# A hybrid SSD, attention and mixture-of-experts layer on one core: SSD decay summed by TensorE, bias split moved to GpSimd, four weight chunks loaded early, the order of the first expert steps changed

## The chip, the core and the metric

One of the cores of a Trainium2 chip runs the whole layer in one launch. The metric is the device time of that launch in microseconds, the median of several runs. Before the change it is 1418.06 us (three runs, 1415.88 to 1419.02).

## What is computed

One layer over 512 tokens of width 1024, batch 1, all in float32. The mixer projects the normed tokens to z, x, B, C, dt (SSD) and q, k, v (differential attention), and `w_out` joins both halves. A mixture of 32 experts follows (top 4 per token), then a gated embedding and a last norm. What the change touches is the decay of the SSD and the experts' biases:

```python
# ssd_chunked, per chunk of 128 tokens
A_cum = jnp.cumsum(A, axis=-1)                       # A = a * dt, the log decay of a step
seg = A_cum[..., :, None] - A_cum[..., None, :]
Lmat = jnp.where(causal, jnp.exp(jnp.where(causal, seg, 0.0)), 0.0)
CB = jnp.einsum('bclgn,bcsgn->bgcls', Cm, Bm)
y_diag = jnp.einsum('bgcls,bgrcls,bcsgrp->bclgrp', CB, Lmat, X)
...
# moe_ffn, per expert
hu = xb @ w_up[e] + b_up[e]
gate = jnp.minimum(hu[..., ::2], SWIGLU_LIMIT)
up = jnp.clip(hu[..., 1::2], -SWIGLU_LIMIT, SWIGLU_LIMIT)
act = (up + 1.0) * gate * jax.nn.sigmoid(SWIGLU_ALPHA * gate)
return act @ w_down[e] + b_down[e]
```

## The kernel before, in words

Each engine has its own program in the source (SyncE issues the weight loads, GpSimd the gathers and scatters), and semaphores join them. Instructions of one engine run in the order written, so what stands behind a wait waits too.

**Input and attention** (to about 170 us). `w_in` arrives in 12 chunks of 1 MB and is split into a high and a low part (`split_in`); TensorE projects in three passes, with the attention of 16 units (4 query blocks of 128 tokens, 4 heads) woven in.

**SSD and output projection** (about 170 to 294 us). Four chunks of 128 tokens. TensorE runs, for chunk c, `ssd_turn(c)` (turns x and B of the chunk to token rows, C·B, and 16 small matmuls of a broadcast step column with a triangle of ones, which give the running sum of the decay to every row), later `ssd_sum(c)` (the sums with the decay, the state and the next state) and `turn_y(c)`. Between them stand matmuls that need none of it: the four z projections (`project(G_Z + j)`), the turns of the attention output (`turn_o`), and the halves `mix(j, h)` of the output projection. VectorE's `ssd_decay(c)` subtracts the running sum by head (L1768, eight instructions a chunk), ScalarE exponentiates (`exp_seg`, L872), VectorE masks and multiplies (L1775, L1784) and so lets `ssd_sum(c)` go. `ssd_rows` and `norm_y` gate and norm the chunk's rows, `add_mixed` adds a finished half to the residual, `norm_rows(1, j)` norms token tile j for the experts (L1575), and ScalarE's `norm_mixed(j)` gives it the sum of squares (L738) and the root (L743). TensorE's `turn_rows(1, j)` waits for the normed tile.

**Biases.** The 32 rows of `b_up` and `b_down` are loaded three times, into partitions 0 to 95 of ring slots 9 and 10. Each float32 bias becomes a sum of three bfloat16 pieces in `bias_tab`: ScalarE copies (L907), VectorE subtracts the copy (L1844), ScalarE copies the rest twice (L914), VectorE subtracts again (L1852), ScalarE copies (L920, which counts `bias_ready`). A one-hot matmul adds an expert's bias from there. Before, the chain is spread over chunks 1 to 3 of the SSD.

**Experts** (from about 295 us). 16 pairs of steps, one expert a step. A step takes the first 64, 96 or 128 tokens of its expert (SMALL, MIDDLE, LARGE); the second step of a pair is always SMALL, the first is what `FIRST_OF_PAIR` says. Experts are sorted by load and `PEELED_RANKS` says which rank goes to the first five pairs. A step's weights are 8 up chunks and 4 down chunks of 1 MB in a ring of 12 slots, which is one expert: SyncE loads the chunk of the next expert when TensorE has used that of the last one (`up_used`, `down_used`). GpSimd gathers the tokens of a step with an indirect DMA (L685) and scatters its results (L695). `make_gates`, `count_extra`, `extra_tables` and `finish_tables` on VectorE, in steps 0 to 3, prepare steps for overfull experts; in this run there are none.

**Tail.** The gate of the embedding, the sum over an expert's rows and the last norm, from about 1330 us.

```python
FIRST_OF_PAIR = [MIDDLE, LARGE, SMALL, LARGE, SMALL] + [MIDDLE] * (PAIRS - PEELED)   # L95
PEELED_RANKS = [0, 1, PAIRS - SMALL_PAIRS, 2, PAIRS - SMALL_PAIRS + 1]               # L98
```

Of the kernel before, what the change touches and what calls it, by code (L numbers as in the profile page):

```python
# [13 lines left out]
ALU = mybir.AluOpType  # L14
ACT = mybir.ActivationFunctionType
AX = mybir.AxisListType.X

P = 128
# [37 lines left out]
def hybrid_ssd_diffattn_moe_ple_kernel(  # L56
# [11 lines left out]
    NG = 2  # L68
# [59 lines left out]
    with ctx:  # L128
# [6 lines left out]
        def sem(name):  # L135
            return ctx.enter_context(nc.semaphore(name))
# [132 lines left out]
        vt_flat = vt[:, :, :].rearrange("p a b -> p (a b)")  # L269
        zs_flat = zs[:, :, :].rearrange("p a b -> p (a b)")  # L270
# [85 lines left out]
        seg_ready = sem("seg_ready")  # L356
# [115 lines left out]
        def _(sp):  # L472
# [195 lines left out]


# [53 lines left out]
        def _(act):  # L723
# [152 lines left out]
            def norm_y(c):  # L876
                act.wait_ge(y_gated, c + 1)
                if c >= 1:
                    act.wait_ge(y_root, c)
                for q in range(NG):  # L880
                    ins = nc.scalar.activation(ysq[:, q * half:(q + 1) * half], yrow[:, q * half:(q + 1) * half],
                                               ACT.Square, accum_out=ssq[:, 16 + q:17 + q])
                    ins.then_inc(y_squared, 1)
                act.wait_ge(y_mean, c + 1)
                nc.scalar.activation(rstd[:, 16:16 + NG], ssq[:, 16:16 + NG], ACT.Sqrt).then_inc(y_root, 1)

            copy_group(G_Z)
            split_out(0)
            square_o(NT - 1)
# [3 lines left out]
            exp_seg(0)  # L893
# [10 lines left out]

            act.wait_ge(bias_rows_loaded, 16 * 2 * PIECES)
            act.wait_ge(attended, UNITS)
            nc.scalar.activation(bias_tab, bias_rows[0:PIECES * E, :], ACT.Copy).then_inc(bias_piece, 1)  # L907
# [3 lines left out]
            act.wait_ge(bias_rest, 1)  # L911
            for q in range(1, PIECES):
                rows = slice(q * E, (q + 1) * E)
                nc.scalar.activation(bias_tab[rows, :], bias_rows[rows, :], ACT.Copy).then_inc(bias_piece, 1)  # L914
# [3 lines left out]
            act.wait_ge(bias_rest, 2)  # L918
            rows = slice((PIECES - 1) * E, PIECES * E)
            nc.scalar.activation(bias_tab[rows, :], bias_rows[rows, :], ACT.Copy).then_inc(bias_ready, 1)  # L920
# [147 lines left out]
        def _(pe):  # L1068
# [136 lines left out]
            def ssd_turn(c):  # L1205

                tok = slice(c * P, (c + 1) * P)
                if c == 0:
                    pe.wait_ge(conv_silu, 2)
                    pe.wait_ge(cum_exp, 1)  # L1210
                    pe.wait_ge(expd, 2 * UNITS)
                else:

                    pe.wait_ge(ssd_read, c)
                    pe.wait_ge(seg_ready, c)
# [8 lines left out]
                for h in range(NH):  # L1224
                    last = mm(ps[:, 4 + h // HG, (h % HG) * P:(h % HG + 1) * P],
                              dts[:, 6, c * NH + h:c * NH + h + 1].to_broadcast([P, P]), upper[:], start=True, stop=True)
                last.then_inc(ssd_turned, 1)

            def ssd_sum(c):

                tok = slice(c * P, (c + 1) * P)
                pe.wait_ge(decay_ready, c + 1)
                if c >= 1:
                    pe.wait_ge(y_gated, c)
                else:
                    pe.wait_ge(o_copied, NT)
# [299 lines left out]
        def _(dve):  # L1536
# [140 lines left out]
            link(v.tensor_scalar(dts[:, 11, :], d[8], -1.0, None, ALU.mult))  # L1677
# [59 lines left out]

            s0_inv = dts[:, 2, 0:UNITS]
            link(v.reciprocal(s0_inv, s0_tab))
            dve.wait_ge(o_squared, UNITS)  # L1740
            for _ in range(2):
                link(v.tensor_tensor(o_sum[:], o_sum[:], s0_inv, ALU.mult))
            v.tensor_scalar(o_sum[:], o_sum[:], 1.0 / VH, SUBLN_EPS, ALU.mult, ALU.add).then_inc(o_mean, 1)
            split_out(0)

# [18 lines left out]

            def ssd_decay(c):
                dve.wait_ge(ssd_turned, c + 1)
                for h in range(NH):
                    ins = v.tensor_scalar(seg[:, h, :], ps[:, 4 + h // HG, (h % HG) * P:(h % HG + 1) * P],  # L1768
                                          dts[:, 11, c * NH + h:c * NH + h + 1], 0.0, ALU.add, ALU.min)
                    if h < NH - 1:  # L1770
                        link(ins)
                ins.then_inc(seg_ready, 1)
                link(v.tensor_copy(xs_tok, ps[:, 2, :]))
                link(v.tensor_copy(b_tok, ps[:, 3, 0:NG * NS]))
                v.tensor_tensor(cb_mask, ps[:, 3, NG * NS:].rearrange("p (q l) -> p q l", q=NG),  # L1775
                                upper[:].unsqueeze(1).to_broadcast([P, NG, P]), ALU.mult).then_inc(ssd_read, 1)
# [3 lines left out]
                link(v.tensor_tensor(by_head(xdec), by_head(xdt), heads(hcol(9, c)), ALU.mult))  # L1780
                dve.wait_ge(ssd_read, c + 1)
                dve.wait_ge(seg_exp, c + 1)
# [40 lines left out]

            ssd_decay(0)
            dve.wait_ge(o_root, 1)
# [7 lines left out]
            split_o(1)  # L1833
            ssd_decay(1)
            split_out(1)
            split_o(2)
            split_o(3)
            ssd_rows(1)
# [4 lines left out]
            dve.wait_ge(bias_piece, 1)  # L1843
            v.tensor_tensor(bias_rows[0:PIECES * E, :], bias_rows[0:PIECES * E, :], bias_tab, ALU.subtract).then_inc(bias_rest, 1)  # L1844
# [5 lines left out]
            rows = slice((PIECES - 1) * E, PIECES * E)  # L1850
            dve.wait_ge(bias_piece, PIECES)
            v.tensor_tensor(bias_rows[rows, :], bias_rows[rows, :], bias_tab[rows, :], ALU.subtract).then_inc(bias_rest, 1)  # L1852
# [374 lines left out]
```

## Time and profile before

| | |
|---|---|
| runs | 1418.06 us median, 1415.88 to 1419.02 |
| the profiled execution | 1415.79 us, of which the span of instructions is 1414.0 us |
| busy over the span | PE 1314.0 us (93%), DVE 472.0 (33%), ACT 265.1 (19%), POOL 101.7 (7%) |
| DMA | 460.11 MB, mean 325 GB/s |
| chain that ended last | PE 62%, DMA 22%, DVE 7%, SyncE's queue 4%, ACT 3% |

PE, DVE, ACT, POOL and SP are TensorE, VectorE, ScalarE, GpSimd and SyncE. The granted clock of TensorE stands as a share of full speed: 1.00 is 2.4 GHz, 0.50 is 1.2 GHz. In the chain, a row is one stretch of the path that ended last: start, duration, what ran. In a timeline a row is a group of instructions: start, busy time, engine, line, operation, output from inputs, and in brackets the idle time in front of it with what ended it.

### The profile page before, as it was taken

The numbers are of one execution on the slowest core, as the hardware profiler recorded it, in microseconds if no ns is written. First come the engines' busy times: TensorE is split into PE (matmuls) and PEld (weight loads), VectorE is DVE, ScalarE is ACT, GpSimd is POOL, SyncE is SP. The second block draws the span as 40 slices with busy tenths as digits, with TensorE's granted clock in tenths as the row PEclk, the third lists the DMA queues.
The fourth block names the chain that finished last, engine by engine and source line by source line (L and its number), as shares of the span: only waits on it lengthen the run. The fifth ranks groups of instructions, "written<-read, shape, count | busy, mean of one in ns | idle before, by whom it ended". The sixth has DMA issues, their size and how long they took to land.

```text
span 1414.0 us, 19412 instructions
## 1 busy us (share of the span) xinstructions
PE 1314.0 (93%) x7224; PEld 570.5 (40%) x7224; DVE 472.0 (33%) x1125; ACT 265.1 (19%) x423; POOL 101.7 (7%) x122
## 2 busy tenths in 40 slices
PE   7999988968999999889999999999999999999986
PEld 5777776653333333222232323323222322323365
DVE  4349866766551111111121212111121212111266
ACT  4334553510100100000000101000010100000335
POOL 1000000000100000100000001100000001100000
PEclk9999989987999999999999999999999999999998
DMA  7421104177999999999999999999999999999851
GB/s 213 127 90 51 40 0 138 34 291 287 383 354 415 417 418 417 417 405 417 416 416 417 417 417 418 418 416 416 416 416 417 418 417 416 417 415 410 306 239 60
DMA packets 105067, 460.11 MB, mean 325 GB/s; under 512 B 19153, under 2 KB 27881, under 8 KB 71778
## 3 DMA queue, kind: packets, MB, share of 16 engines
q1 hardware_dynamic: 98304, 442.75, 78.4%
q0 software_dynamic: 6720, 16.80, 3.1%
q8 instruction: 28, 0.46, 0.1%
q14 instruction: 13, 0.11, 0.0%
q10 hardware_dynamic: 2, 0.00, 0.0%
HBM read 449.41 MB, written 14.68 MB: 328 GB/s over the span
## 4 chain that ended last, share of the span: by engine, by line
PE 62%; DMA 22%; DVE 7%; SPq 4%; ACT 3%; issue 2%; DVEq 0%; POOLq 0%; ACTq 0%
PE ps L1394 44%; DMA ring<-in_w_up_dram 19%; PE ps L1115 8%; PE ps L1372 2%; SPq L515 2%; DMA ring<-in_w_down_dram 2%; SPq L507 2%; PE ps L1507 1%; PE ps L1290 1%; PE ps L1284 1%; DVE work L1768 1%; PE ps L1162 1%; DVE xres L2126 1%; PE ps L1238 1%; DMA ring<-in_w_in_dram 1%
## 5 line engine op out<-in xcount | busy, mean ns | idle before, releaser
L1394 PE MATMUL ps<-ring,qkT 128*64 128x512 f32 (+1 forms) x2944 | 587.9, 600 | 35.1 <-DMA ring<-in_w_up_dram 34.7
L1394 PEld LDWEIGHTS ps<-ring,qkT 128*64 128x64 f32 (+1 forms) x2944 | 163.8, 129 | 418.8 <-issue 335.5
L1394 PE MATMUL ps<-ring,xbcT 128*64 128x512 f32 (+1 forms) x1856 | 296.3, 510 | 3.8 <-DMA ring<-in_w_down_dram 3.7
L1925 DVE TENSOR_SCALAR qkT<-ps 128x512 f32<-128x512 f32 (+2 forms) x32 | 26.4, 825 | 511.0 <-PE ps L1394 511.0
L1394 PEld LDWEIGHTS ps<-ring,xbcT 128*64 128x64 f32 (+1 forms) x1856 | 91.1, 125 | 186.6 <-issue 164.7
L695 POOL DMA_INDIRECT y_rows<-zs,scatter_idx x46 | 46.5, 1012 | 869.3 <-ACT zs L957 447.8
L943 ACT ACTIVATE qkT<-ps 128x512 f32<-128x512 f32 (+2 forms) x33 | 23.3, 707 | 360.4 <-PE ps L1372 360.4
L1880 DVE TENSOR_REDUCE slot_tok<-ps 128x1 f32<-128x2 f32 (+1 forms) x34 | 5.5, 160 | 228.3 <-PE ps L1366 228.3
L948 ACT ACTIVATE xbcT<-ps 128x512 f32<-128x512 f32 (+2 forms) x32 | 22.5, 704 | 303.4 <-PE ps L1372 303.4
L685 POOL DMA_INDIRECT zs<-hn_rows,gather_idx x48 | 49.8, 1037 | 361.5 <-issue 323.8
L957 ACT ACTIVATE zs<-ps 128x512 f32<-128x512 f32 (+2 forms) x32 | 22.5, 704 | 271.6 <-PE ps L1394 271.6
L1115 PE MATMUL ps<-h_hi,in_hi 128*128 128x512 f32 x128 | 52.8, 412 | 0.0
L1115 PE MATMUL ps<-h_lo,in_hi 128*128 128x512 f32 x128 | 50.9, 398 | 0.0
L1115 PE MATMUL ps<-h_hi,in_lo 128*128 128x512 f32 x128 | 50.9, 398 | 0.0
L1874 DVE TENSOR_SCALAR vt<-slot_of,pos_tab 128x128 bf16<-128x128 bf16 x196 | 35.1, 250 | 0.1
L1587 DVE TENSOR_TENSOR in_lo<-ring,in_hi 128x2048 fp32r<-128x2048 f32 x12 | 27.4, 2290 | 13.8 <-ACT in_hi L757 13.7
L1115 PE MATMUL ps<-in_hi,h_hi 128*128 128x512 f32 x64 | 27.2, 425 | 4.7 <-DVE in_lo L1587 4.7
L1507 PE MATMUL ps<-gate_hi,gT 128*128 128x512 f32 x96 | 27.4, 408 | 2.4 <-DVE gT L2142 2.4
L1372 PEld LDWEIGHTS ps<-ident,zs 128*128 128x128 f32 x166 | 18.1, 144 | 28.4 <-issue 26.0
L1115 PEld LDWEIGHTS ps<-h_hi,in_hi 128*128 128x128 f32 x128 | 24.5, 192 | 11.7 <-issue 6.8
L1290 PE MATMUL ps<-ring,hT 128*128 128x512 f32 x64 | 28.7, 592 | 0.0
L1372 PE MATMUL ps<-ident,zs 128*128 128x128 f32 x166 | 26.0, 289 | 2.3 <-DMA zs<-hn_rows,gather_idx 2.3
(360 smaller groups left out, 1224.1 us busy)
## 6 DMA issues: line engine op xcount, KB each, us to landing
ring<-in_w_up_dram SPq DMA_DIRECT2D x256, 1024.0 KB, 20.2
ring<-in_w_down_dram SPq DMA_DIRECT2D x128, 1024.0 KB, 24.7
ring<-in_w_in_dram SPq DMA_DIRECT2D x12, 1024.0 KB, 5.7
ring<-y_rows SPq DMA_DIRECT2D x3, 2048.0 KB, 9.7
ring<-in_w_out_dram SPq DMA_DIRECT2D x4, 1024.0 KB, 4.9
ring<-in_w_ple_gate_dram SPq DMA_DIRECT2D x4, 1024.0 KB, 9.4
xres<-in_x_dram SPq DMA_DIRECT2D x4, 512.0 KB, 5.0
hn_rows<-work SPq DMA_DIRECT2D x4, 512.0 KB, 2.7
```

Source lines behind the costliest of these rows:

```text
L507: sp.dma_start(ring[:, k, :], w_up[0, e, k * P:(k + 1) * P, :] if isinstance(e, int) else w_up[0, bass.ds(e, 1), k * P:(k + 1) * P, :].rea ...
L515: sp.dma_start(ring[:, DOWN_SLOT + c, :].rearrange("p (f n) -> p f n", f=2), src.rearrange("(f p) n -> p f n", p=P)).then_inc(down_loaded[ ...
L685: nc.gpsimd.indirect_dma_start(xg[:, g.at:g.at + g.width], None, hn_rows.rearrange("t (a n) -> (t a) n", n=g.width), bass.IndirectOffsetOn ...
L695: nc.gpsimd.indirect_dma_start(y_rows.rearrange("t (a n) -> (t a) n", n=g.width), bass.IndirectOffsetOnAxis(ap=scatter_idx[2 if odd else q ...
L1115: last = mm(bank, stationary, moving, start=(k == 0 and part == 0), stop=(k == KD - 1 and part == 2))
L1290: last = mm(bank, yT[:, 2 * (c - 2) + f, j * P:(j + 1) * P], ring[:, OUT_RAW[c], f * D + h * BANK:f * D + (h + 1) * BANK], start=False, st ...
L1372: last = nc.tensor.transpose(ps[:, 6 + q // 4, (q % 4) * P:(q % 4 + 1) * P], rows[:, q * P:(q + 1) * P], ident[:])
L1394: last = mm(ps[p * g.rows:(p + 1) * g.rows, bank, 0:n], stationary, moving[:, p * n:(p + 1) * n], start=start, stop=stop, skip_group_check ...
L1507: last = mm(ps[:, 2 * (j % 2) + h, :], x_part[:, k, :], w_part[:, f * D + h * BANK:f * D + (h + 1) * BANK], start=(k == 0 and part == 0), ...
L1587: v.tensor_tensor(in_lo[m % IN_PARTS][:], ring[:, m % IN_RING, :], in_hi[m % IN_PARTS][:], ALU.subtract).then_inc(in_lo_ready, 1)
L1874: ins = v.tensor_scalar(slot_hot[:, q, j, :], slots, pos_tab[:, j, bass.ds(i, 1)], None, ALU.is_equal)
L1925: v.tensor_scalar(gate, ps[:, 0:banks, 0:BANK:2], SWIGLU_LIMIT, None, ALU.min).then_inc(gate_clamped, 1)
```

## The change

Five parts. (1) `make_decay` writes, on VectorE and a chunk or two ahead, a matrix of steps masked by the triangle (`decay_w`, in the buffer of v, which is free by then); TensorE's 16 small matmuls take it as the stationary operand and give the difference of the running sums at once. The eight instructions at L1768 go, ScalarE exponentiates from PSUM, and also copies B (`b_tok`); VectorE does x, `xdt` and `xdec` meanwhile. (2) In the order of VectorE and ScalarE the split of `w_out` and the mean of the attention rows go behind the decay of chunk 0, and ScalarE's table for the square root is loaded ahead of each `norm_y` by a small instruction. (3) The biases are split behind chunk 2 of the SSD, with both subtractions on GpSimd. (4) Up chunk 7 and down chunk 0 of the first expert load with the biases, down chunks 1 and 2 as soon as the biases are out of the slots; so six chunks, not ten, load after the last `mix`. (5) The SMALL first steps come in the second and fourth pair, the LARGE ones in the third and fifth.

```diff
-    FIRST_OF_PAIR = [MIDDLE, LARGE, SMALL, LARGE, SMALL] + [MIDDLE] * (PAIRS - PEELED)
+    FIRST_OF_PAIR = [MIDDLE, SMALL, LARGE, SMALL, LARGE] + [MIDDLE] * (PAIRS - PEELED)
-    PEELED_RANKS = [0, 1, PAIRS - SMALL_PAIRS, 2, PAIRS - SMALL_PAIRS + 1]
+    PEELED_RANKS = [0, PAIRS - SMALL_PAIRS, 1, PAIRS - SMALL_PAIRS + 1, 2]
+        decay_w = [carve(vt_flat, b * NH * P, [NH, P]) for b in range(2)]
@@ SyncE
+            load_up(0, 7)
+            load_down(0, 0)
             load_down(0, 3)
...
-            for j in range(NT - 1):
-                store_hn(j)
+            store_hn(0)
+            store_hn(1)
+            sp.wait_ge(bias_ready, 1)
+            load_down(0, 1)
+            load_down(0, 2)
+            store_hn(2)
             sp.wait_ge(mixed, 2 * NT)
             for k in (0, 1, 2, 4):
                 load_up(0, k)
             store_hn(NT - 1)
-            for k in (5, 6, 7):
+            for k in (5, 6):
                 load_up(0, k)
-            load_down(0, 0)
-            sp.wait_ge(bias_ready, 1)
-            load_down(0, 1)
-            load_down(0, 2)
@@ GpSimd
+            for q in range(1, PIECES):
+                rows = slice(0, PIECES * E) if q == 1 else slice(q * E, PIECES * E)
+                pool.wait_ge(bias_piece, 1 if q == 1 else PIECES)
+                nc.gpsimd.tensor_tensor(bias_rows[rows, :], bias_rows[rows, :], bias_tab[rows, :], ALU.subtract).then_inc(bias_rest, 1)
@@ ScalarE
             def exp_seg(c):
-                act.wait_ge(seg_ready, c + 1)
-                nc.scalar.activation(seg, seg, ACT.Exp).then_inc(seg_exp, 1)
+                act.wait_ge(ssd_turned, c + 1)
+                nc.scalar.activation(seg.rearrange("p (a h) k -> p a (h k)", a=2), ps[:, 4:6, :], ACT.Exp).then_inc(seg_exp, 1)
+                nc.scalar.activation(b_tok, ps[:, 3, 0:NG * NS], ACT.Copy).then_inc(seg_exp, 1)
...
             def norm_y(c):
+                link(nc.scalar.activation(rstd[:, 15:16], ones[:, 0:1], ACT.Sqrt))
...
+            norm_y(2)
+            exp_seg(3)
+            copy_y(2)
+            act.wait_ge(bias_rows_loaded, 16 * 2 * PIECES)
+            act.wait_ge(ssd_turned, NT)
+            nc.scalar.activation(bias_tab, bias_rows[0:PIECES * E, :], ACT.Copy).then_inc(bias_piece, 1)
+            norm_y(3)
...
+            copy_y(3)
             act.wait_ge(bias_rest, 1)
             for q in range(1, PIECES):
                 rows = slice(q * E, (q + 1) * E)
                 nc.scalar.activation(bias_tab[rows, :], bias_rows[rows, :], ACT.Copy).then_inc(bias_piece, 1)
+            norm_mixed(0)
+            norm_mixed(1)
             act.wait_ge(bias_rest, 2)
             rows = slice((PIECES - 1) * E, PIECES * E)
             nc.scalar.activation(bias_tab[rows, :], bias_rows[rows, :], ACT.Copy).then_inc(bias_ready, 1)
-            norm_mixed(0)
-            copy_y(3)
-            for j in range(1, NT):
+            for j in range(2, NT):
                 norm_mixed(j)
@@ TensorE, ssd_turn and ssd_sum
+                pe.wait_ge(decay_w_ready, c + 1)
...
-                              dts[:, 6, c * NH + h:c * NH + h + 1].to_broadcast([P, P]), upper[:], start=True, stop=True)
+                              decay_w[c % 2][:, h, :], upper[:], start=True, stop=True)
...
                 pe.wait_ge(decay_ready, c + 1)
+                pe.wait_ge(seg_exp, 2 * c + 2)
@@ VectorE
+            def make_decay(c):
+                if c >= 2:
+                    dve.wait_ge(ssd_turned, c - 1)
+                v.scalar_tensor_tensor(decay_w[c % 2], upper[:].unsqueeze(1).to_broadcast([P, NH, P]), 0.5,
+                                       hcol(6, c).unsqueeze(2).to_broadcast([P, NH, P]), ALU.is_lt, ALU.mult).then_inc(decay_w_ready, 1)
             def ssd_decay(c):
                 dve.wait_ge(ssd_turned, c + 1)
-                for h in range(NH):
-                    ins = v.tensor_scalar(seg[:, h, :], ps[:, 4 + h // HG, (h % HG) * P:(h % HG + 1) * P],
-                                          dts[:, 11, c * NH + h:c * NH + h + 1], 0.0, ALU.add, ALU.min)
...
-            dve.wait_ge(bias_piece, 1)
-            v.tensor_tensor(bias_rows[0:PIECES * E, :], bias_rows[0:PIECES * E, :], bias_tab, ALU.subtract).then_inc(bias_rest, 1)
...
-            dve.wait_ge(bias_piece, PIECES)
-            v.tensor_tensor(bias_rows[rows, :], bias_rows[rows, :], bias_tab[rows, :], ALU.subtract).then_inc(bias_rest, 1)
```

Three places show how the order moves. The first is VectorE at the start of the SSD, from its last copy of attention rows. `work` holds the decay (`seg`), x and the masks, `dts` the tables of steps, `out_lo` the low part of `w_out`, `vt` the new masked steps. Before:

```order
L1739 RECIPROCAL dts<-dts 128x16
L1742 TENSOR_TENSOR o_sum<-o_sum,dts 128x16 [waits o_squared,dve_step]
L1742 TENSOR_TENSOR o_sum<-o_sum,dts 128x16 [waits dve_step]
L1743 TENSOR_SCALAR o_sum<-o_sum 128x16 [waits dve_step]
L1734 SCALAR_TENSOR_TENSOR out_lo_73<-ring,subln,out_hi_71 128x2048 [waits out_hi_ready]
L1768 TENSOR_SCALAR work<-ps,dts 128x128 [waits ssd_turned]
L1768 TENSOR_SCALAR work<-ps,dts 128x128 [waits dve_step] x7
L1773 COPY work<-ps 128x512
```

and now:

```order
L1774 SCALAR_TENSOR_TENSOR vt<-upper,dts 128x1024 x2
L1833 RECIPROCAL dts<-dts 128x16
L1779 COPY work<-ps 128x512 [waits ssd_turned,dve_step]
L1780 TENSOR_TENSOR work<-work,dts 128x512 [waits dve_step]
L1783 TENSOR_TENSOR work<-work,dts 128x512 [waits cum_exp,dve_step]
L1785 TENSOR_TENSOR work<-ps,upper 128x256 [waits seg_exp,dve_step]
L1789 TENSOR_TENSOR work<-work 128x512 [waits ssd_read]
L1789 TENSOR_TENSOR work<-work 128x512 [waits dve_step]
L1794 TENSOR_TENSOR work<-work,dskip 128x512
L1837 TENSOR_TENSOR o_sum<-o_sum,dts 128x16 [waits o_squared,dve_step]
```

The eight instructions are gone, two wide ones stand ahead of the chunk, and the mean of the attention rows and the split of `w_out` stand behind its decay. The second place is ScalarE from the last decay chunk on; `vt` is now `bias_tab`, `ring` the bias rows, `hT` the turned y of a chunk, and the pair `work,ssq<-xres` and `rstd<-ssq` is `norm_mixed`. Before:

```order
L872 ACTIVATE work<-work 128x1024 [waits seg_ready]
L867 ACTIVATE hT<-ps 128x4x128 [waits mix_turned]
L920 ACTIVATE vt<-ring 32x3072 [waits bias_rest]
L881 ACTIVATE work,ssq<-work 128x256 [waits y_root,y_gated]
L885 ACTIVATE rstd<-ssq 128x2 [waits y_mean]
L738 ACTIVATE work,ssq<-xres 128x1024 [waits squared,mixed_added]
L743 ACTIVATE rstd<-ssq 128x1 [waits scaled]
L867 ACTIVATE hT<-ps 128x4x128 [waits mix_turned]
```

and now:

```order
L877 ACTIVATE hT<-ps 128x4x128 [waits mix_turned]
L926 ACTIVATE vt<-ring 96x3072 [waits ssd_turned,bias_rows_loaded]
L898 ACTIVATE rstd<-ssq 128x2 [waits y_mean]
L877 ACTIVATE hT<-ps 128x4x128 [waits mix_turned]
L938 ACTIVATE vt<-ring 32x3072 [waits bias_rest]
L938 ACTIVATE vt<-ring 32x3072
L748 ACTIVATE work,ssq<-xres 128x1024 [waits squared,mixed_added]
L753 ACTIVATE rstd<-ssq 128x1 [waits scaled]
L748 ACTIVATE work,ssq<-xres 128x1024 [waits squared,mixed_added]
L753 ACTIVATE rstd<-ssq 128x1 [waits scaled]
L943 ACTIVATE vt<-ring 32x3072 [waits bias_rest]
```

`norm_mixed(0)` stood ahead of the last copy of y, and now stands behind it and behind two bias copies that wait for GpSimd. The third place is GpSimd, which had nothing between its constants and the first gather, and now has:

```order
L670 IOTA part_i 128x3 [waits consts_ready]
L678 TENSOR_TENSOR ring<-ring,vt 96x3072 [waits bias_piece,consts_ready]
L678 TENSOR_TENSOR ring<-ring,vt 32x3072 [waits bias_piece]
L695 DMA zs<-hn_rows,gather_idx_56 128x512 [waits hn_stored1,gather_idx_ready,hn_stored0]
L695 DMA zs<-hn_rows,gather_idx_57 128x256
```

The first subtraction covers 96 partitions, the second 32, both over 3072 elements.

## Rows read from the trace of the kernel before

**Rows 1.** Windows: stretch, its length, busy time of five engines, PEclk, DMA share, GB/s.

```profile
400.00:420.00 20.00, 20.00 (x98) 6.84 (x96) 5.23 (x6) 1.66 (x2) 0.00 (x0) 1.00 0.86 318
...
440.00:1300.00 860.00, 822.48 (x4804) 257.96 (x4800) 151.59 (x506) 74.21 (x109) 82.89 (x81) 1.00 1.02 416
```

**Rows 2.** Waits, 165 to 330 us: us in total, times, longest.

```profile
PE ps L1238 <- DVE work L1784: 8.7, 3, 5.6
...
PE ps L1266 <- DVE oT_lo L1752: 4.2, 1, 4.2
```

**Rows 3.** The chain that ended last, chunks 0 and 1 of the SSD.

```profile
170.33 5.50 PE ps L1115 x24
...
189.78 3.68 PE ps L1238 x16
193.46 1.81 PE ps L1244 x4
195.27 6.35 PE ps L1115 x24
...
217.69 3.31 PE ps L1238 x16
221.00 1.81 PE ps L1241 x4
222.82 1.67 PE ps L1244 x4
```

**Rows 4.** The chain, from chunk 3 of the SSD to the first gather.

```profile
262.84 2.00 PE ps L1238 x16
264.84 0.92 PE ps L1241 x4
265.76 0.86 PE ps L1244 x4
...
278.98 0.44 PE ps L1266 x4
...
294.32 1.16 ACT work L738 x2
...
296.12 1.28 DVE work L1575
...
317.48 6.50 DMA zs<-hn_rows,gather_idx
```

**Rows 5.** Timeline of VectorE, 165 to 390 us.

```profile
182.38 3.05 DVE L1768 TENSOR_SCALAR work<-ps,dts 128x128 f32<-128x128 f32 x8
...
242.19 3.35 DVE L1844 TENSOR_TENSOR ring<-ring,vt 96x3072 f32<-96x3072 f32 x1
...
268.25 0.69 DVE L1797 TENSOR_TENSOR work<-work 128x512 f32<-128x512 f32 x1
...
274.13 0.69 DVE L1758 TENSOR_TENSOR xres<-ps,xres 128x512 f32<-128x512 f32 x1
...
388.52 1.21 DVE L2008 TENSOR_TENSOR xbcT<-xbcT,pos_tab 128x1024 f32<-128x1024 f32 x1
```

**Rows 6.** Timeline of ScalarE: bias copies and the copy of a turned y.

```profile
223.07 2.77 ACT L907 ACTIVATE vt<-ring 96x3072 bf16<-96x3072 f32 x1 [4.74 <-DMA ring<-in_b_down_dram]
...
245.57 5.55 ACT L914 ACTIVATE vt<-ring 32x3072 bf16<-32x3072 f32 x2 [4.74 <-DVE ring L1844]
...
260.54 0.60 ACT L867 ACTIVATE hT<-ps 128x512 f32<-128x512 f32 x1 [0.96 <-PE ps L1266]
```

**Rows 7.** Timeline of GpSimd: a cast, the first gather's second DMA, a later gather.

```profile
5.57 0.29 POOL L658 CAST slot_of<-work 128x128 bf16<-128x128 int32 x1
...
319.03 1.01 POOL L685 DMA_INDIRECT zs<-hn_rows,gather_idx  x1 [0.30 <-issue]
...
388.04 1.04 POOL L685 DMA_INDIRECT zs<-hn_rows,gather_idx  x1 [0.30 <-issue]
```

**Rows 8.** The gathers' line, L685: time from issue to landing.

```profile
DMA to landing us min/median/max: 3.4/7.4/8.2
```

More of the change, by code:

```diff
@@ L355, in hybrid_ssd_diffattn_moe_ple_kernel @@
         ssd_read = sem("ssd_read")
-        seg_ready = sem("seg_ready")
+        decay_w_ready = sem("decay_w_ready")
         seg_exp = sem("seg_exp")
@@ L885, in norm_y @@
                 nc.scalar.activation(rstd[:, 16:16 + NG], ssq[:, 16:16 + NG], ACT.Sqrt).then_inc(y_root, 1)
+            square_o(NT - 1)
             copy_group(G_Z)
             split_out(0)
-            square_o(NT - 1)
+            exp_seg(0)
             split_out(1)
@@ L910, in _ @@
             copy_y(1)
[L911 to L914, printed above, removed]
             norm_y(2)
@@ L917, in _ @@
             copy_y(2)
-            act.wait_ge(bias_rest, 2)
-            rows = slice((PIECES - 1) * E, PIECES * E)
-            nc.scalar.activation(bias_tab[rows, :], bias_rows[rows, :], ACT.Copy).then_inc(bias_ready, 1)
+            act.wait_ge(bias_rows_loaded, 16 * 2 * PIECES)
+            act.wait_ge(ssd_turned, NT)
+            nc.scalar.activation(bias_tab, bias_rows[0:PIECES * E, :], ACT.Copy).then_inc(bias_piece, 1)
             norm_y(3)
@@ L926, in norm_mixed @@
                 root_of_tile(NT + j)
-            norm_mixed(0)
-            copy_y(3)
-            for j in range(1, NT):
+            copy_y(3)
+            act.wait_ge(bias_rest, 1)
+            for q in range(1, PIECES):
+                rows = slice(q * E, (q + 1) * E)
+                nc.scalar.activation(bias_tab[rows, :], bias_rows[rows, :], ACT.Copy).then_inc(bias_piece, 1)
+            norm_mixed(0)
+            norm_mixed(1)
+            act.wait_ge(bias_rest, 2)
+            rows = slice((PIECES - 1) * E, PIECES * E)
+            nc.scalar.activation(bias_tab[rows, :], bias_rows[rows, :], ACT.Copy).then_inc(bias_ready, 1)
+            for j in range(2, NT):
                 norm_mixed(j)
@@ L1214, in ssd_turn @@
                     pe.wait_ge(ssd_read, c)
-                    pe.wait_ge(seg_ready, c)
+                    pe.wait_ge(seg_exp, 2 * c)
                     pe.wait_ge(state_updated, c)
+                pe.wait_ge(decay_w_ready, c + 1)
                 for t in range(XT):
@@ L1735, in split_out @@
                                        ALU.mult, ALU.subtract).then_inc(out_lo_ready, 1)
[L1738 to L1744, printed above, removed]
             def norm_o(b):
@@ L1780, in ssd_decay @@
                 link(v.tensor_tensor(by_head(xdec), by_head(xdt), heads(hcol(9, c)), ALU.mult))
+                dve.wait_ge(seg_exp, 2 * c + 2)
+                v.tensor_tensor(cb_mask, ps[:, 3, NG * NS:].rearrange("p (q l) -> p q l", q=NG),
+                                upper[:].unsqueeze(1).to_broadcast([P, NG, P]), ALU.mult).then_inc(ssd_read, 1)
                 dve.wait_ge(ssd_read, c + 1)
-                dve.wait_ge(seg_exp, c + 1)
                 for q in range(NG):
@@ L1822, in norm_y @@
                 dve.wait_ge(y_ssd_ready, c + 1)
+            make_decay(0)
+            make_decay(1)
+            s0_inv = dts[:, 2, 0:UNITS]
+            link(v.reciprocal(s0_inv, s0_tab))
             ssd_decay(0)
+            dve.wait_ge(o_squared, UNITS)
+            for _ in range(2):
+                link(v.tensor_tensor(o_sum[:], o_sum[:], s0_inv, ALU.mult))
+            v.tensor_scalar(o_sum[:], o_sum[:], 1.0 / VH, SUBLN_EPS, ALU.mult, ALU.add).then_inc(o_mean, 1)
+            split_out(0)
             dve.wait_ge(o_root, 1)
@@ L1833, in _ @@
             split_o(1)
+            make_decay(2)
             ssd_decay(1)
@@ L1837, in _ @@
             split_o(3)
+            make_decay(3)
             ssd_rows(1)
@@ L1849, in _ @@
             add_mixed(1, 1)
-            rows = slice((PIECES - 1) * E, PIECES * E)
-            dve.wait_ge(bias_piece, PIECES)
-            v.tensor_tensor(bias_rows[rows, :], bias_rows[rows, :], bias_tab[rows, :], ALU.subtract).then_inc(bias_rest, 1)
             ssd_rows(3)
```

11 lines of the change are left out of this document (removed).

## Prediction

> **What bounds the kernel now.** I read the windows first. From 440 to 1300 us the DMA engines are busy without a gap (share 1.02, 416 GB/s) and TensorE, though it counts as busy, follows them; between 400 and 420 us the share falls to 0.86 and the rate to 318 GB/s [rows 1]. So the experts' stage lasts as long as its bytes need, and an edit can only help there in two ways: the first step starts sooner, or the DMA queue loses less time before it runs full. The bytes are the same before and after, since the same 31 experts load once the first step runs. Next I read the waits and the chain ahead of that stage. In the SSD TensorE waits three times for the decay (8.7 us in all, the longest 5.6) and once, 4.2 us, for a part of the attention output [rows 2]. After the two long waits it also runs at the lower clock: the 16 small matmuls of `ssd_sum` take 3.68 and 3.31 us in chunks 0 and 1, and 2.00 in chunk 3, where the wait ahead of them was shorter [rows 3, 4]. Last, the first gather lands 6.50 us after its issue, behind the ten chunks that load after the last `mix` [rows 4].
>
> **The SSD.** Removed are the eight subtractions of each chunk, 3.05 us [rows 5], and ahead of the first chunk the split of `w_out` and the mean of the attention rows. What stays between the end of `ssd_turn(0)` and its sum is at most what stood between the last L1768 and that sum: 189.78 less 185.43, 4.3 us [rows 3, 5]. TensorE meanwhile projects for 5.50 us [rows 3]. So the first sum no longer waits: 5.6 us go, and with them the lower clock behind it. That cost is 3.68 + 1.81 + 6.35 = 11.84 us for work that takes 2.00 + 0.86 + 5.50 = 8.36 at full clock, 3.5 us [rows 3, 4]. The wait of 4.2 us went through the split of the second part of `w_out`, which now starts some 3 us sooner behind the decay of chunk 1, beside the last projection; it goes, and so does its clock: 3.31 + 1.81 + 1.67 against 2.00 + 0.92 + 0.86, 3.0 us. The other 3.1 us of waits for the decay (8.7 less 5.6) go for the reason of chunk 0. Gross: 8.7 + 4.2 + 3.5 + 3.0 = 19.4 us. Short waits take their place, as when the turns of the attention output now wait for a z tile that ScalarE copies behind a table load and `norm_y(0)`; I allow 2.2 us, of the order of the two short waits that go. Net 17.2 us: `ssd_sum(3)` starts at 262.84 - 17.2 = 245.6 us and `turn_y(3)` could start at 278.98 - 17.2 = 261.8 [rows 4].
>
> At nothing I cost: `make_decay`, four instructions of some 1.2 us (as L2008, two operands of 1024 elements, [rows 5]), in VectorE's idle time while TensorE projects or mixes; uncovered, they would be 5 us. The new loads of the square root's table run while ScalarE waits for gated rows. Four chunks of 1.05 MB load while the DMA engines are all but idle; at 416 GB/s they would be 10 us. The 16 decay matmuls keep count and size.
>
> **The biases.** This is where most of it is given back. ScalarE copies the biases after the y of chunk 2 (0.60 us), from 246.2 to 249.0 us (2.77) [rows 6]. GpSimd subtracts 3072 elements. The trace has no such instruction there. Below stands VectorE's 3.35 us for the very same one [rows 5]; a GpSimd cast of 128 elements takes 0.29 us, so 24 times that is 7.0 us, and if each of the two operands costs as much, 13.9 us [rows 7]. I take 7.0, from the only engine row. By the Trainium skill (GPSIMD Engine Reference, section 3.1) a two-operand GpSimd instruction takes 4497 ns for 2048 elements, an estimate of 6.7 us here, which would take 0.6 us off the sum below.
>
> In the program, ScalarE's order is now `copy_y(3)`, a wait for the first subtraction, two bias copies (5.55 us, [rows 6]), then `norm_mixed(0)`. Queued behind the wait are all four token norms, and TensorE waits for the first of them in `turn_rows(1, 0)`, ahead of `mix(3, 0)`. Before, that turn ran without a wait, at 278.98 + 0.44 = 279.4 us [rows 4].
>
> Whether VectorE can stream two operands from SBUF while GpSimd does is not in the trace. The nearest rows are a gather instruction of GpSimd at 388.04 us and L2008, which starts inside it and takes its usual 1.21 us [rows 5, 7]: no wait. But a gather instruction reads one index a partition, where the subtraction streams two operands of 3072, so the row says little. Bounds: no wait, or a wait to the end of each subtraction. I take the second as the likelier. The first subtraction then ends at 256.0; the gated rows of chunk 3 follow (from L1797 to the end of L1758 that took 6.6 us, [rows 5]), so `turn_y(3)` starts at 262.6, not 261.8. With 0.44 and 0.60 ScalarE's copies run from 263.6 to 269.2, the second subtraction to 276.2, and the norm of tile 0 (L1575, 1.28 us, [rows 4]) to 277.5: 1.9 us sooner than before. TensorE, idle for 14 us, then loses to the lower clock what it lost in rows 3, between 3.0 and 3.5 us, say 3.2. The mix ends 1.3 us **later** than before: all 17.2 us are given back.
>
> The row alone would have the two engines side by side. The Trainium skill (SBUF — State Buffer, section on the two separate sides) says otherwise: VectorE and GpSimd share a port pair as an exclusive lock, which an instruction of VectorE with two SBUF inputs needs against a GpSimd instruction that reads SBUF, and the loser is blocked for the whole instruction. By the row the sum is that of the first rival, by the rule it is this one; no run here shows the rule.
>
> **The first gather.** Six chunks after the last `mix` need 15 us, not 25, and are through when the gather starts. The least time to landing of all gathers is 3.4 us [rows 8]; the second of the two is issued at 319.03 [rows 7], so it can land at 322.4 instead of 323.98: 1.6 us. Nothing else of the early loads is on the path, as all twelve chunks were there already when the first step began.
>
> **The order of steps.** With a LARGE step third, TensorE frees slots slower than the queue could fill them, while it is still a full ring behind; that is the dip at 400 to 420 us. With three SMALL steps behind the first it catches up before the LARGE one comes. The dip is worth 20 x (1 - 318/416) = 4.7 us by the rate, 20 x (1 - 0.86/1.02) = 3.1 by the share [rows 1]; I take 3.9.
>
> **Sum.** +1.3 - 1.6 - 3.9 = -4.2 us. The profiled execution took 1415.79 us, 2.3 under the median of the runs; against it the change gives 1411.6, against the median **1413.9**.
>
> **Rivals.** (a) *GpSimd and VectorE run side by side.* Then `turn_y(3)` starts at 261.8, the copies end at 268.4, the norm follows in 3.1 us (294.32 to 297.40, [rows 4]), to 271.5: 7.9 us sooner, less 3.2 for the clock, 4.7. With 1.6 and 3.9 the kernel takes 10.2 us less, 1407.9. The gather row speaks for it. (b) *Slower:* GpSimd is slow and VectorE waits for it. Every microsecond of a subtraction then costs two, as both stand in the path, so above 7.0 + 4.2/2 = 9.1 us the kernel is slower; at 13.9 the first norm ends at 291.3 and the mix 15.1 us late, 9.6 in all, 1427.7. The cast's row, one operand, leaves it open. (c) *The order and the early loads don't do what they say:* the LARGE steps stall the queue at their new place too and the gather lands no sooner; then 5.5 us of the forecast stay out, 1419.4. For it: a LARGE step is longer than its transfer wherever it stands. Against it: the second LARGE step of before lies in the stretch at 416 GB/s [rows 1].
>
> **Chances.** Forecast 0.48 (own range 1411 to 1417, by GpSimd's time and the dip), (a) 0.32, (b) 0.07, (c) 0.13. Under 0.2%, 2.8 us, a measurement of this kernel can't tell from no change, so faster means under 1415.2: (a) almost whole, two thirds of the forecast and a little of (c), 0.68. Slower, over 1420.9: (b) and a share of the others, 0.11. The same: 0.21. The range takes (a), the forecast and most of (c): 1405.5 to 1419.5.
>
> **What would show it.** Right: no wait of TensorE ahead of the sums of chunks 0 and 1 and full clock there; `turn_y(3)` near 262 us; then one long wait of TensorE, 9 us in rival (a) and 14 in the forecast, ended by the first token norm; VectorE's L1575 (now at another line) starting with GpSimd's second end; the first gather landing in some 3.4 us; no stretch under 400 GB/s behind the first step. Wrong: waits left ahead of the sums, the token norm ahead of GpSimd's end, or a dip at the new LARGE steps.

## The result and the profile after

The changed kernel takes 1403.42 us (median of four runs, 1402.91 to 1407.48) against 1417.89 us before in the same comparison: ratio 0.9906, interval 0.9884 to 0.9928. That is faster than the 1413.9 us forecast and below the range. The medians differ by 14.5 us; the profiled execution took 1402.91 us, 12.9 less than that of before, and the readings of this section are from these two executions.

The windows of the changed kernel, in the columns of [rows 1] (the five busy times are TensorE's matmuls, its weight loads, VectorE, ScalarE, GpSimd):

```profile
170.00:260.00 90.00, 87.27 (x442) 67.02 (x440) 61.47 (x91) 43.25 (x69) 6.04 (x1) 1.00 0.25 80
260.00:280.00 20.00, 6.59 (x25) 5.21 (x25) 10.25 (x11) 12.82 (x13) 5.99 (x1) 0.66 0.29 95
...
400.00:420.00 20.00, 20.00 (x100) 7.14 (x98) 3.98 (x12) 2.14 (x3) 3.08 (x3) 1.00 1.03 415
440.00:1300.00 860.00, 825.79 (x4838) 260.19 (x4836) 154.98 (x500) 76.06 (x110) 80.86 (x79) 1.00 1.01 415
```

TensorE keeps full clock through the SSD, and the dip at 400 to 420 us is gone. The stretch from 260 to 280 us is new: TensorE is busy for 6.59 of 20 us. The waits of TensorE from 170 to 330 us say on what:

```profile
PE ps L1096 <- DVE work L1591: 13.4, 1, 13.4
...
PE ps L1272 <- ACT zs L783: 1.8, 2, 1.5
PE ps L1282 <- DVE oT_lo L1758: 0.9, 1, 0.9
```

The waits for the decay [rows 2] are gone; the one for the attention output is 0.9 instead of 4.2 us, and two waits for z tiles come to 1.8. In their place stands one wait of 13.4 us for the first normed tile. Three timelines show how it comes about; first GpSimd's two subtractions and its first gather:

```profile
247.14 6.04 POOL L678 TENSOR_TENSOR ring<-ring,vt 96x3072 f32<-96x3072 f32 x1 [239.42 <-ACT vt L926]
266.29 5.99 POOL L678 TENSOR_TENSOR ring<-ring,vt 32x3072 f32<-32x3072 f32 x1 [13.12 <-ACT vt L938]
313.27 1.25 POOL L695 DMA_INDIRECT zs<-hn_rows,gather_idx  x1 [40.98 <-issue]
```

VectorE beside them (the multiplication L1802 was L1797, the norm L1591 was L1575):

```profile
247.26 0.69 DVE L1801 TENSOR_TENSOR work<-ps,dts 128x512 f32<-128x512 f32 x1 [2.82 <-PE ps L1260]
247.99 5.74 DVE L1802 TENSOR_TENSOR work<-work 128x512 f32<-128x512 f32 x1
...
258.22 0.69 DVE L1764 TENSOR_TENSOR xres<-ps,xres 128x512 f32<-128x512 f32 x1
...
268.12 5.25 DVE L1591 SCALAR_TENSOR_TENSOR work<-xres,rstd,zs 128x1024 f32<-128x1024 f32 x1
...
274.50 1.28 DVE L1591 SCALAR_TENSOR_TENSOR work<-xres,rstd,zs 128x1024 f32<-128x1024 f32 x1
```

And ScalarE's two bias copies, with the first token norm queued behind them:

```profile
260.67 5.54 ACT L938 ACTIVATE vt<-ring 32x3072 bf16<-32x3072 f32 x2
266.24 1.06 ACT L748 ACTIVATE work<-xres 128x1024 f32<-128x1024 f32 x1
```

VectorE's multiplication starts inside the first subtraction and takes 5.74 us, where its twin of before took 0.69 [rows 5]; the norm starts inside the second and takes 5.25 us, until 1.1 us after GpSimd's end at 272.28, where it took 1.28 [rows 4] and takes 1.28 again at 274.50. L1801, which reads one operand from PSUM, takes 0.69 beside GpSimd. So the forecast's wait is real. Its first half costs nothing: the last gated rows and the addition at 258.22 are done before `turn_y(3)` starts at 259.58. In the second half 4.0 of TensorE's 13.4 us are this hold (5.25 less 1.28); most of the rest is ScalarE's two bias copies, 5.5 us, ahead of the norm. The chain around the second half:

```profile
259.58 0.45 PE ps L1282 x4
...
273.42 1.97 PE ps L1096 x8
275.39 3.43 PE ps L1300 x12
...
282.26 0.87 PE ps L1096 x8
283.13 2.77 PE ps L1300 x12
...
289.37 0.70 DVE xres L1764
...
320.53 0.25 PE ps L1382 x4
```

The first turn takes 1.97 and the products behind it 3.43 us; at full clock, a tile later, 0.87 and 2.77. The low level costs 1.76 us. No gather stands in this chain: the first is issued at 313.27 us and the tables end last, just ahead of the first step. That step and two later pieces of the chain:

```profile
320.78 24.63 PE ps L1410 x135
...
489.96 23.32 DMA ring<-in_w_down_dram
...
701.69 24.54 DMA ring<-in_w_up_dram
```

From about 490 us loads stand in the chain. The same two points in the chain of before, the end of the mix and the first step:

```profile
293.59 0.70 DVE xres L1758
...
327.34 25.77 PE ps L1394 x136
```

The steps of the prediction's sum, on the two profiled executions:

| stretch | forecast, us | measured, us | worked out from |
|---|---|---|---|
| to the start of `turn_y(3)` | -17.2 | -19.4 | 259.58 - 278.98 |
| from there to the end of the mix | +18.5 | +15.2 | (289.37 - 259.58) - (293.59 - 278.98) |
| to the first step | -1.6 | -2.3 | (320.78 - 289.37) - (327.34 - 293.59) |
| from there to the end | -3.9 | -6.3 | (1401.1 - 320.78) - (1414.0 - 327.34) |
| sum (of unrounded rows) | -4.2 | -12.9 | 1401.1 - 1414.0 |

0.9 us of the first row is none of the change: the attention stage ended that much earlier in this execution (169.40 against 170.33). The SSD's first turn of before, then its first turn and last sum in the changed kernel:

```profile
175.66 0.60 PE L1218 MATMUL ps<-ident,xbcT 128*128 128x128 f32 x4
```

```profile
174.73 0.60 PE L1233 MATMUL ps<-ident,xbcT 128*128 128x128 f32 x4
...
243.54 1.90 PE L1254 MATMUL ps<-work 128*128 128x64 f32 x16
```

From the one to the other it is 68.81 instead of 87.18 us (to 262.84, [rows 4]), 18.4 less.

### The profile page after: what moved, and what is told of

It is laid out like the page before. It is cut to its first block, busy times and chain, and to the rows that moved or that the text cites. A ratio compares the mean times of both kernels' runs of the same rounds, so it can differ in the third digit from the quotient of the medians.

```text
span 1401.1 us, 19393 instructions
## 1 busy us (share of the span) xinstructions
PE 1305.6 (93%) x7224; PEld 566.5 (40%) x7224; DVE 466.8 (33%) x1090; ACT 266.9 (19%) x431; POOL 115.8 (8%) x124
## 4 chain that ended last, share of the span: by engine, by line
PE 64%; DMA 25%; DVE 6%; ACT 3%; issue 1%; SPq 0%; DVEq 0%; ACTq 0%
PE ps L1410 44%; DMA ring<-in_w_up_dram 21%; PE ps L1129 8%; DMA ring<-in_w_down_dram 4%; PE ps L1306 2%; PE ps L1388 2%; PE ps L1300 2%; PE ps L1523 1%; DMA ring<-in_w_in_dram 1%; DVE xres L2138 1%; PE ps L1176 1%; PE ps L1096 1%; ACT in_hi L767 1%; PE ps L1498 1%; DVE in_lo L1603 0%
## 5 line engine op out<-in xcount | busy, mean ns | idle before, releaser
L678 POOL TENSOR_TENSOR ring<-ring,vt 96x3072 f32<-96x3072 f32 (+1 forms) x2 | 12.0, 6014 | 252.5 <-ACT vt L926 239.4
```

## The experiments

**The order of steps, undone.** The tables of L95 and L98 as before, all else as changed.

```diff
-    FIRST_OF_PAIR = [MIDDLE, SMALL, LARGE, SMALL, LARGE] + [MIDDLE] * (PAIRS - PEELED)
+    FIRST_OF_PAIR = [MIDDLE, LARGE, SMALL, LARGE, SMALL] + [MIDDLE] * (PAIRS - PEELED)
-    PEELED_RANKS = [0, PAIRS - SMALL_PAIRS, 1, PAIRS - SMALL_PAIRS + 1, 2]
+    PEELED_RANKS = [0, 1, PAIRS - SMALL_PAIRS, 2, PAIRS - SMALL_PAIRS + 1]
```

> The changed kernel with the two tables of the order of steps as before (LARGE steps second and fourth pair). Theory 1 (the forecast's term): the dip at 400 to 420 us, 318 against 416 GB/s, comes back and the kernel is 3.9 us (3.1 to 4.7) slower than the changed kernel, 1407.3 us. Theory 2 (the order carries all that the changed kernel gained behind the start of its first step): the trace of the changed kernel shows 6.3 us (12.9 in all less 6.56 up to that start), so some 6.3 us slower, 1409.7 us. Rival (the DMA queue hides the order anyway): no difference, 1403.4 us.

1408.52 us against 1416.09 before, ratio 0.9947 (0.9935 to 0.9959). Less the changed kernel's 0.9906 that is 0.0041 with an uncertainty of 0.0025: 5.8 us, 3.5 either way. Its windows:

```profile
380.00:400.00 20.00, 20.00 (x96) 6.69 (x94) 11.59 (x17) 0.60 (x1) 1.11 (x2) 1.00 0.95 369
400.00:420.00 20.00, 20.00 (x102) 6.83 (x100) 7.12 (x20) 2.25 (x3) 2.04 (x2) 1.00 0.94 342
```

The dip is back, and it is wider than one window: against the 416 GB/s of the steady part, 20 x (1 - 369/416) + 20 x (1 - 342/416) = 5.8 us by the rate. Its chain, with the start of the first step and a load in the steady part:

```profile
320.81 24.65 PE ps L1410 x136
...
706.62 24.74 DMA ring<-in_w_up_dram
```

The step starts where it did (320.78) and the load 4.9 us later (701.69). The rival of no difference falls. Between the forecast's 3.9 and 6.3 the time alone doesn't decide; the chain up to that load says 4.9.

**The order of steps, alone.** The kernel before with the two new tables, nothing else (the same diff on the other kernel, reversed).

> The kernel before with the new order of steps and nothing else. Theory 1 (the forecast's term): the dip at 400 to 420 us goes, 3.9 us less than before. Theory 2 (from the undone order, where the chain was 4.9 us later at 700 us): 4.9 us less. Rival (the order pays only where the first step starts early): under 2 us.

1411.29 us against 1415.72, ratio 0.9965 (0.9951 to 0.9978): 4.9 us, 1.9 either way. Its rate from 360 to 460 us lies between 413 and 421 GB/s. The first step and the same load in its chain:

```profile
328.41 24.92 PE ps L1394 x136
...
708.84 24.57 DMA ring<-in_w_up_dram
```

From the one to the other it is 380.43 us, as in the changed kernel (701.69 - 320.78 = 380.91), where the order undone has 385.81. The order pays without the early start, so the two terms add.

**The early loads, undone.**

```diff
-            load_up(0, 7)
-            load_down(0, 0)
             load_down(0, 3)
...
-            sp.wait_ge(bias_ready, 1)
-            load_down(0, 1)
-            load_down(0, 2)
...
-            for k in (5, 6):
+            for k in (5, 6, 7):
                 load_up(0, k)
+            load_down(0, 0)
+            sp.wait_ge(bias_ready, 1)
+            load_down(0, 1)
+            load_down(0, 2)
```

> The changed kernel with the four weight chunks loaded where they were before the change. Theory 1 (the forecast's term): the first gather lands behind all chunks again, its landing grows from 3.4 us by at least 1.6 us, and the first step starts 1.6 us later; 1405.0 us. Theory 2 (from the changed trace, where the first step started 2.4 us sooner beyond the shift of the last mix): 2.4 us, 1405.8 us, and the gather stands in the chain that ends last again. Theory 3: the four chunks also let the queue run full sooner and carry part of what was gained behind the first step's start; then over 4 us. Rival (the tables for the first step set its start anyway): no difference.

1407.54 us, ratio 0.9938 (0.9925 to 0.9950), 4.5 us more than the changed kernel and 3.6 either way. The time is too coarse here; the chain is not:

```profile
276.95 4.03 PE ps L1298 x12
...
288.06 3.45 PE ps L1304 x8
315.42 6.55 DMA zs<-hn_rows,gather_idx
325.32 25.39 PE ps L1408 x136
```

The gather is back in the chain with 6.55 us to its landing. The last piece of the mix starts 2.16 us later than in the changed kernel (285.90), of which 1.6 comes from the attention stage (it ends that much later) and the rest from the clock; the first step starts 4.54 us later (320.78). What is left, 2.4 us, is theory 2. Theory 3 falls: from the start of the first step to the load at 706.51 us it is 381.19 us here, 380.91 in the changed kernel.

**The token norms ahead of the bias copies.** ScalarE's order behind the SSD; SyncE's wait for the biases goes behind the loads, and GpSimd's first gather behind its last subtraction.

```diff
+            norm_mixed(0)
             copy_y(3)
+            norm_mixed(1)
+            norm_mixed(2)
             act.wait_ge(bias_rest, 1)
             for q in range(1, PIECES):
...
-            norm_mixed(0)
-            norm_mixed(1)
+            norm_mixed(NT - 1)
             act.wait_ge(bias_rest, 2)
```

> The changed kernel with ScalarE's three token norms that need nothing of the biases (tiles 0, 1, 2) ahead of its two bias copies, the last norm ahead of the last bias copy, and SyncE's wait for the biases behind the loads, where it was before. Theory (the 13.4 us wait of TensorE is the second half of the bias chain, and nothing else is late there): the first turn of a normed tile starts near 263 us instead of 273.4, the wait shrinks from 13.4 to about 3 us, its lower clock goes, and the last half of the mix ends near 277 us instead of 289.4; the kernel takes 1391 us. Rival 1 (the second subtraction, now some 270 to 276 us, holds up VectorE's norm of tile 3 or its additions): the mix ends sooner all the same but the last turn comes 5 us later; 1396 us. Rival 2 (the chunks that load after the mix and the tables set the start of the first step): the mix ends sooner and the kernel gains less than 4 us, 1400 us.

**1390.25 us**, ratio 0.9821 (0.9809 to 0.9834): 12 us less than the changed kernel, 3.6 either way. What is left of the wait, then the second subtraction, then VectorE beside it:

```profile
PE ps L1096 <- DVE work L1591: 0.8, 1, 0.8
```

```profile
271.28 6.01 POOL L677 TENSOR_TENSOR ring<-ring,vt 32x3072 f32<-32x3072 f32 x1 [17.53 <-ACT vt L941]
```

```profile
275.74 0.69 DVE L1764 TENSOR_TENSOR xres<-ps,xres 128x512 f32<-128x512 f32 x1 [4.38 <-PE ps L1306]
...
278.27 1.28 DVE L1591 SCALAR_TENSOR_TENSOR work<-xres,rstd,zs 128x1024 f32<-128x1024 f32 x1
```

The mix ends at 275.74 us, near the 277 expected. The subtraction still takes 6.01 us, to 277.29, but beside it VectorE now has an addition with one operand in PSUM (at 275.74, 0.69 us), and the last norm starts behind it. Neither rival came.

**Which GpSimd instruction holds VectorE.** The first subtraction becomes a fill, the second a copy.

```diff
-                nc.gpsimd.tensor_tensor(bias_rows[rows, :], bias_rows[rows, :], bias_tab[rows, :], ALU.subtract)
+                if q == 1:
+                    nc.gpsimd.memset(bias_rows[rows, :], 0.0)
+                else:
+                    nc.gpsimd.tensor_copy(bias_rows[rows, :], bias_tab[rows, :])
```

> The changed kernel with GpSimd's first subtraction replaced by a fill of the same 96 x 3072 elements (writes only) and the second by a copy of one operand of 32 x 3072; the second and third piece of each bias are left out. Theory 1 (VectorE waits because the GpSimd instruction reads from SBUF): the multiplication of VectorE that starts beside the fill takes its usual 0.69 us, the norm that starts beside the copy still waits for its end. Theory 2 (any long GpSimd instruction that touches SBUF stops it): both wait, in place of 0.69 and 1.28 us they take as long as GpSimd does. Theory 3 (only a GpSimd instruction with two operands stops it): neither waits.

One run, 1399.56 us. GpSimd, then VectorE's multiplication (here L1805) and norm (L1594):

```profile
247.08 2.66 POOL L679 MEMSET ring<- 96x3072 f32 x1 [239.36 <-ACT vt L929]
266.25 2.74 POOL L681 CAST ring<-vt 32x3072 f32<-32x3072 bf16 x1 [16.50 <-ACT vt L941]
```

```profile
247.95 0.69 DVE L1805 TENSOR_TENSOR work<-work 128x512 f32<-128x512 f32 x1
...
268.08 1.98 DVE L1594 SCALAR_TENSOR_TENSOR work<-xres,rstd,zs 128x1024 f32<-128x1024 f32 x1
```

Beside the fill the multiplication takes its usual 0.69 us. The norm starts 0.91 us before the copy's end and takes 0.70 us too long. Theory 1: a GpSimd instruction that reads SBUF holds VectorE, one that only writes doesn't. Each was met by one VectorE instruction; the subtraction had held both (5.74 and 5.25 us). The Trainium skill (SBUF — State Buffer, section on the two separate sides) has it so: an exclusive lock, taken by a VectorE instruction with two SBUF inputs only against a GpSimd instruction that reads SBUF. The trace agrees.

**The subtractions in six pieces.**

```diff
-                nc.gpsimd.tensor_tensor(bias_rows[rows, :], bias_rows[rows, :], bias_tab[rows, :], ALU.subtract).then_inc(bias_rest, 1)
+                for b in range(6):
+                    cols = slice(b * BANK, (b + 1) * BANK)
+                    ins = nc.gpsimd.tensor_tensor(bias_rows[rows, cols], bias_rows[rows, cols], bias_tab[rows, cols], ALU.subtract)
+                ins.then_inc(bias_rest, 1)
```

> The changed kernel with each of GpSimd's two subtractions cut into six of 512 columns. Theory 1 (VectorE is held to the end of the one instruction that GpSimd is in, and gets in between two of them): VectorE's multiplication beside the first subtraction takes at most 0.69 + 1.0 us in place of 5.74, its norm beside the second at most 1.28 + 1.0 in place of 5.25, so the first turn of a normed tile comes near 270.4 us in place of 273.4, and the kernel takes 1400 us. Theory 2 (GpSimd keeps VectorE out through the whole series): as the changed kernel, 5.2 us and more for the norm, 1403 us. Rival (six instructions cost GpSimd much more than one): the second series takes over 8 us, the biases come later, but nothing waits for them; then the time is set by how VectorE gets in alone.

1400.09 us, ratio 0.9886 (0.9870 to 0.9902), which the time doesn't tell from the changed kernel. GpSimd's pieces (shortest, median and longest in ns, then first and last start) and VectorE between them:

```profile
L680 POOL TENSOR_TENSOR ring<-ring,vt x12: 1150/1258/2140, 248.1 to 274.8; 96x512 f32<-96x512 f32 x6, 32x512 f32<-32x512 f32 x6
```

```profile
248.93 0.87 DVE L1805 TENSOR_TENSOR work<-work 128x512 f32<-128x512 f32 x1
...
269.06 1.52 DVE L1594 SCALAR_TENSOR_TENSOR work<-xres,rstd,zs 128x1024 f32<-128x1024 f32 x1
...
271.71 2.08 DVE L1594 SCALAR_TENSOR_TENSOR work<-xres,rstd,zs 128x1024 f32<-128x1024 f32 x1
```

The multiplication takes 0.87 us, the norms 1.52 and 2.08: VectorE gets in between two pieces, theory 1. GpSimd in turn is held: a piece takes 1150 ns at least and 2140 at most (one that starts at 269.47 us, inside the first norm, takes 2.13 us), and six take 8.3 and 8.7 us in place of 6.04 and 5.99, so the rival's longer series came too. TensorE's wait shrinks from 13.4 to 9.7 us; what remains is mostly ScalarE's two copies, which the pieces don't touch.

**The biases where they were.** The chain back on VectorE and ScalarE among chunks 1 to 3, with the step columns of the last two chunks elsewhere.

```diff
-        decay_w = [carve(vt_flat, b * NH * P, [NH, P]) for b in range(2)]
+        decay_w = [carve(vt_flat, b * NH * P, [NH, P]) for b in range(2)] + [carve(ring[:, DOWN_SLOT, :], b * NH * P, [NH, P]) for b in range(2)]
...
+            dve.wait_ge(bias_piece, 1)
+            v.tensor_tensor(bias_rows[0:PIECES * E, :], bias_rows[0:PIECES * E, :], bias_tab, ALU.subtract).then_inc(bias_rest, 1)
             ssd_rows(2)
...
-                nc.gpsimd.tensor_tensor(bias_rows[rows, :], bias_rows[rows, :], bias_tab[rows, :], ALU.subtract).then_inc(bias_rest, 1)
```

> The changed kernel with the biases where and on which engine they were before (subtractions on VectorE, spread over chunks 1 to 3 of the SSD). So that their table can fill that early, the step columns of chunks 2 and 3 lie in the ring slot of the first down chunk, which therefore loads some 45 us later. Theory 1 (the forecast: the move of the biases costs 17.2 + 1.3 = 18.5 us): the mix ends 18.5 us sooner than the 293.6 us of before less what the attention stage varies, near 275 us, and the kernel takes about 1387 us. Theory 2 (the move costs what the last experiment took away and no more): as that experiment, a mix that ends near 276 us and 1390 us. Rival (VectorE's 6.7 us and ScalarE's 11 us of bias work between the decays bring waits back ahead of the sums): sums of chunks 2 and 3 wait for the decay, the mix ends at 280 to 285 us, and the kernel takes 1395 to 1399 us.

**1389.80 us**, ratio 0.9817 (0.9804 to 0.9830), as the kernel with the norms first. The mix ends at 275.25 us. One wait for the decay is left in the SSD:

```profile
PE ps L1247 <- DVE work L1782: 0.7, 1, 0.7
```

Theory 2, by the time: theory 1's 1387 us is 0.9797 of the 1415.72 us before and lies under the interval, while the mix's end fits both. The SSD takes 69.77 us from its first turn to its last sum, 1.0 more than with the biases gone: that is all that moving them won there. The move cost 0.0089 of the time, 12.6 us with 3.6 either way; by the chain the mix ends 14.1 us later (289.37 for 275.25).

**What took the first wait.** VectorE's mean and its split of `w_out` ahead of the first decay again.

```diff
-            ssd_decay(0)
             dve.wait_ge(o_squared, UNITS)
...
             split_out(0)
+            ssd_decay(0)
```

> The changed kernel with VectorE's mean of the attention rows and its split of w_out's first part ahead of the first decay again, as before the change; the step columns and everything else stay. In the changed trace the decay takes VectorE 4.1 us from 177.9 to the product that lets the sum go, and TensorE is free at 183.1 us. Theory 1 (the subtractions by head carried the first wait): the split runs 177.5 to 179.8 us, the decay to some 184 us, TensorE waits under 1 us, keeps full clock, and the kernel takes 1403 to 1404 us. Theory 2 (the split and the mean ahead of the decay carried it): a wait of 3 us or more ahead of the first sum, lower clock behind it, and 1406 us or more.

1402.50 us, ratio 0.9902 (0.9886 to 0.9919). The wait ahead of the sums:

```profile
PE ps L1254 <- DVE work L1789: 0.6, 1, 0.6
```

Theory 1: what was taken out of the decay itself, above all the subtractions by head (3.05 us), carried 5.0 of the 5.6 us; the order on VectorE brings the last 0.6. Which share of the 5.0 is ScalarE's (the exponential straight from PSUM, the copy of B, its own order) this run doesn't separate.

## Why the prediction was wrong

**The bound** was read rightly: the experts' stage follows its bytes at 415 GB/s, and what moved the time is where it starts and whether the queue runs dry.

**The SSD** went as forecast: 18.4 us for 17.2. With the biases where they were it is still 17.4 (87.18 less 69.77). The short waits came to 2.7 us (1.8 and 0.9) for the 2.2 allowed.

**The biases** are the step that failed, as "all 17.2 us are given back" and "the mix ends 1.3 us later". The mechanism was right, a wait of VectorE to the end of each subtraction and TensorE's turn behind ScalarE, GpSimd and the norm in line. The sizes were not. From `turn_y(3)` to the mix's end the forecast adds 18.5 us, the trace 15.2. Of the 3.3 between, the second subtraction is 1.0 (5.99 for 7.0: the cast of 128 elements that was scaled by 24 seems to hold a fixed part, as a copy of 3072, of other types, took 2.74 us where 24 casts would be 7.0). The clock is 1.4 (1.76 for 3.2: it was priced by what followed a wait of 5.6 us, and a wait of 13.4 cost less). The delay of `turn_y(3)` by the first subtraction is 0.8: not there, as that subtraction ended at 253.18, the last gated rows at 258.19 and the addition at 258.91, all ahead of 259.58. So at this length only one of the two subtractions stood in the path, where rival (b) counts both. The Trainium skill's figure (GPSIMD Engine Reference, section 3.1) had given an estimate of 6.7 us, nearer than 7.0 but also high.

**The first gather**: 2.3 us in the table and 2.4 by the early loads undone, for 1.6. The shortest landing of before, 3.4 us, was no floor: TensorE reads the gathered rows at 318.00 us without a wait, 3.2 us after the second issue (314.82), and the shortest landing in the changed kernel is 2.5 us. The gather left the chain and the tables took its place, so in this chain a faster gather would gain nothing.

**The order of steps**: 4.9 us by the chain and by the kernel with the order alone, for 3.9. The dip was priced in one window of 20 us; two windows near it (402 GB/s from 360 us and 401 from 420 us, before) were short as well, 0.7 us each, and 4.7 + 1.4 = 6.1 by the rate. Of the 6.3 us behind the first step's start another 1.1 is that step itself, 24.63 us instead of 25.77, a term that the forecast put at nothing. The windows in which the granted clock rises within it, before and then changed:

```profile
333.00:334.00 1.00, 1.00 (x12) 0.32 (x8) 0.00 (x0) 0.00 (x0) 0.00 (x0) 0.73 0.00 0
```

```profile
324.00:325.00 1.00, 1.00 (x6) 0.24 (x2) 0.00 (x0) 0.00 (x0) 0.00 (x0) 0.72 0.50 193
```

The clock is 0.50 in each microsecond of the step before these and 1.00 behind them: about 6.2 us at the low level before, 3.8 in the changed kernel. Half of the difference is 1.2 us. With the order alone it was about 4.4 us at the low level, and the step took 24.92. With the order undone it took 24.65 us, so the shorter step doesn't need the new order. Why the clock rose sooner stays open.

**The rivals.** Side by side (a) is out by 5.74 and 5.25 us; that the measured time lies beyond its 1407.9 us is no evidence for it. Slower (b) needed 9.1 us a subtraction; it is 6.0. That order and early loads bring nothing (c) is out by three experiments. **The range** ended at 1405.5 because its fast end was a rival that held the same small terms for the gather and the order. All four terms missed to the same side, and no bound was carried there. The biases missed by 3.3 us, the stretch behind the first step's start by 2.4, the SSD by 1.2 and the gather by 0.7.

## What to carry to other kernels

Price a move by what is queued behind it: the decay's 17 us came whole, and some 13 of them went again into a move of the biases that won 1.0 us, because the token norms then stood behind bias copies on ScalarE. The norms first, or the biases left alone, took 12 us less than the changed kernel, and these two versions are the fastest of all. Before giving GpSimd work that reads SBUF, look at which instructions with both operands in SBUF VectorE runs beside it, and place it beside work that reads one from PSUM. When several terms rest on a window's edge, a shortest case or a scaled short instruction, give each its own bound in the range on both sides.

## What the runs showed of the hardware

A fill of 96 x 3072 elements by GpSimd (2.66 us) left VectorE's multiplication at its 0.69 us; a copy of 32 x 3072 (2.74) held its norm, 1.98 us for 1.28. Partitions didn't count for the subtraction: 96 x 3072 took 6.04 us and 32 x 3072 took 5.99. The hold goes both ways: between VectorE's instructions a piece of 512 columns took GpSimd up to 2.14 us instead of 1.15. And a longer idle time of TensorE did not cost more at the low clock: 3.5 us were lost behind a wait of 5.6 [rows 3], 1.76 behind one of 13.4. The work behind those two isn't the same, but with the subtractions in six pieces the same work as in the latter lost 2.3 us behind a wait of 9.7 (1.97 and 4.01 us for 0.87 and 2.77). What differs is how long the clock stayed at 0.50: to 197 us from the sums at 189.78 before, to about 276.8 from the turns at 273.42 in the changed kernel.
